# A decoder layer on eight cores: weight requests ordered behind the pieces of x, and the first block's work in halves

## What was changed

The list of steps splits a segment's input products into two halves (`jj` 0 and 1). In the first block the squares and the norm of the next segment stand between the halves of a segment, instead of ahead of both; ScalarE and VectorE do both of their evictions there at the second half. All five segments of x come in quarters, each with a semaphore of its own. GpSimd's requests of the first four weight blocks wait: block 0 for quarter 1 of segment 0, block 1 for quarter 1 of segment 3, blocks 2 and 3 for the last quarter of segment 4. Everything behind the first block is as it was.

```diff
--- before.py
+++ after.py
@@ -73,10 +73,18 @@
         for bi in range(kh // 2):
             for i, s in enumerate(order):
                 if f == 1 and (ti, bi) == (0, 0):
-                    for n in ([0, 1] if i == 0 else [i + 1] if i < 4 else []):
-                        yield ("sq", "f1", n)
-                        yield ("nrm", "f1", n)
-                yield ("in", ti, bi, s)
+
+                    if i == 0:
+                        yield ("sq", "f1", 0)
+                        yield ("nrm", "f1", 0)
+                    yield ("in", ti, bi, s, 0)
+                    if i < 4:
+                        yield ("sq", "f1", i + 1)
+                        yield ("nrm", "f1", i + 1)
+                    yield ("in", ti, bi, s, 1)
+                    continue
+                yield ("in", ti, bi, s, 0)
+                yield ("in", ti, bi, s, 1)
                 if f == 2 and (ti, bi, i) == (0, 0, 0):
                     yield ("nrm", "f2", 0)
             if f == 1 and (ti, bi) == (0, 1):
@@ -343,8 +351,7 @@
     init_in = Tally(sem("dma_init"), 16)
     poolw_in = Tally(sem("dma_poolw"), 16)
     w_in = [Tally(sem(f"dma_w{i}"), 16) for i in range(4)]
-    x0_in = [Tally(sem(f"dma_x0_{i}"), 16) for i in range(4)]
-    x_in = [Tally(sem(f"dma_x{i}"), 16) for i in range(5)]
+    x_in = {(i, q): Tally(sem(f"dma_x{i}_{q}"), 16) for i in range(5) for q in range(4)}
     mem_in = Tally(sem("dma_mem"), 16)
     k_in = [Tally(sem(f"dma_k{i}"), 16) for i in range(2)]
     v_in = [Tally(sem(f"dma_v{i}"), 16) for i in range(2)]
@@ -353,7 +360,7 @@
     st_st = Tally(sem("dma_states_out"), 16)
     y_st = Tally(sem("dma_y_out"), 16)
     tallies = [group, act_out, dve_out, sq_made, act_ln, rstd_made, h_made, act_copy, dve_step, mixed, const_made, kv_made,
-               init_in, poolw_in, mem_in, st_in, kv_st, st_st, y_st] + w_in + x0_in + x_in + k_in + v_in
+               init_in, poolw_in, mem_in, st_in, kv_st, st_st, y_st] + w_in + list(x_in.values()) + k_in + v_in
 
     banks, rstds, sgs = Slots(), Slots(), Slots()
 
@@ -372,7 +379,7 @@
     def x_last(stage, s, o):
 
         if stage == "f1":
-            return (x0_in[o // 2], o // 2) if s == 0 else (x_in[s], s)
+            return x_in[s, o // 2], (s, o // 2)
         return dve_out, {"mi": ("fo", 1, 2, s, o), "xq": ("mo", s, o), "f2": ("xo", s, o), "fin": ("fo", 2, 2, s, o)}[stage]
 
 
@@ -446,11 +453,10 @@
                 elif step[0] == "xv":
                     memory_values()
                 elif step[0] == "in":
-                    _, ti, bi, s = step
-                    for jj in range(2):
-                        jl = bi * 2 + jj
-                        unit(("g", f, ti, jl, s), act_out, B_IN[f, ti, bi], jj * 128, hT, s, (f"f{f}", s))
-                        unit(("u", f, ti, jl, s), dve_out, B_IN[f, ti, bi], 256 + jj * 128, hT, s)
+                    _, ti, bi, s, jj = step
+                    jl = bi * 2 + jj
+                    unit(("g", f, ti, jl, s), act_out, B_IN[f, ti, bi], jj * 128, hT, s, (f"f{f}", s))
+                    unit(("u", f, ti, jl, s), dve_out, B_IN[f, ti, bi], 256 + jj * 128, hT, s)
                 elif step[0] == "fo":
                     out_unit(f, *step[1:])
                 elif step[0] == "fo2":
@@ -624,8 +630,11 @@
                         for mc in range(2):
                             copy_out(Vst[:, mc * 1024 + cb * 512:mc * 1024 + (cb + 1) * 512], bank(("v", mc, cb))[:, :], ("v", mc, cb))
                 elif step[0] == "in":
-                    _, ti, bi, s = step
-                    for jl in (bi * 2, bi * 2 + 1):
+                    _, ti, bi, s, jj = step
+                    if f == 1 and (ti, bi, jj) == (0, 0, 0):
+                        continue
+
+                    for jl in ((0, 1) if f == 1 and (ti, bi) == (0, 0) else (bi * 2 + jj,)):
                         key = ("g", f, ti, jl, s)
                         n = NS[s]
                         i = sgs.next(act, 2, dve_out, ("u", f, ti, jl, s))
@@ -1004,7 +1015,10 @@
                 pool.wait_ge(group, ("sav", i - 2))
             g.dma_start(out=Vb[i % 2], in_=cv_d[i * 128:(i + 1) * 128, :]).then_inc(*v_in[i % 2].mark(i))
 
-        fetch(3)
+
+        for b, (i, q) in ((0, (0, 1)), (1, (3, 1)), (2, (4, 3)), (3, (4, 3))):
+            pool.wait_ge(x_in[i, q], (i, q))
+            fetch(b)
         g.dma_start(out=poolw[:], in_=pool_w[:, :]).then_inc(*poolw_in.mark("poolw"))
         fetch(B_AT["xq"][1])
 
@@ -1034,12 +1048,10 @@
             return (xT[:, k0:k1, C0[i]:C0[i] + NS[i]],
                     x_d[:, 8 * C0[i] + k0 * NS[i]:8 * C0[i] + k1 * NS[i]].rearrange("p (k t) -> p k t", k=k1 - k0))
 
-        for q in range(4):
-            o_, i_ = x_part(0, 2 * q, 2 * q + 2)
-            s.dma_start(out=o_, in_=i_).then_inc(*x0_in[q].mark(q))
-        for i in range(1, 5):
-            o_, i_ = x_part(i, 0, 8)
-            s.dma_start(out=o_, in_=i_).then_inc(*x_in[i].mark(i))
+        for i in range(5):
+            for q in range(4):
+                o_, i_ = x_part(i, 2 * q, 2 * q + 2)
+                s.dma_start(out=o_, in_=i_).then_inc(*x_in[i, q].mark((i, q)))
         s.dma_start(out=memT, in_=mem_d.rearrange("p (k m) -> p k m", k=8)).then_inc(*mem_in.mark("mem"))
         sp.wait_ge(act_out, ("kt", 7))
         s.dma_start(out=nk_p[:, :], in_=Z[:, 2048:4096]).then_inc(*kv_st.mark("k"))
```

## What the kernel has to compute

```python
def _rms(x, g):
    y = x * lax.rsqrt(jnp.mean(x * x, axis=-1, keepdims=True) + EPS)
    return y * g

def _swiglu_half(x, g, w_in, w_out):
    h = _rms(x, g)
    gate, up = jnp.split(h @ w_in, 2, axis=-1)
    return x + 0.5 * ((jax.nn.silu(gate) * up) @ w_out)

def _layer(x, ...):
    x = _swiglu_half(x, g_ffn1, w_ffn1_in, w_ffn1_out)      # the opening, where the change acts
    ...                                                     # mixing and its projection, cross attention
    x = _swiglu_half(x, g_ffn2, w_ffn2_in, w_ffn2_out)
    return x, new_pool, new_conv
```

## Where the time went without the edit

| | |
|---|---|
| median of 3 runs | 1465.15 us (1463.84 to 1465.67) |
| profiled execution: its own time / span of the slowest core | 1466.04 us / 1464.5 us |
| PE busy | 1384.6 us (95%) |
| DVE / ACT busy | 573.5 us (39%) / 375.7 us (26%) |
| chain that ended last: PE / DMA xT<-x | 85% / 3% |
| granted TensorE clock, mean of the core | 0.992 |
| spans of the eight cores | 1457.2 to 1464.5 us |

### Profiler output for the unedited kernel

The page is one execution under the profiler, slowest core; times in us unless marked ns, Lnnn a source line. Parts: engine busy times, 40 slices in busy tenths (PEclk is TensorE's granted clock), DMA queues, the critical chain, the costliest instruction groups (busy, mean ns, idle before and its releaser), DMA issues.

```text
span 1464.5 us, 21516 instructions; the slowest of 8 cores (1457.2 to 1464.5 us)
## 1 busy us (share of the span) xinstructions
PE 1384.6 (95%) x7948; PEld 737.4 (50%) x7948; DVE 573.5 (39%) x1021; ACT 375.7 (26%) x719; POOL 43.1 (3%) x85
## 2 busy tenths in 40 slices
PE   0799999999999999799999989999999999999996
PEld 0345555555555554445555655555555555555553
DVE  0432532224222256676663235642342224322265
ACT  1633011110111134443334444331101110011132
POOL 0000000000000000000100111000000000000000
PEclk9999999999999999999999999999999999999998
DMA  9611172130721303000725697122122111311024
GB/s 162 223 22 30 30 128 45 30 58 1 133 40 30 58 17 58 16 1 15 123 37 100 117 149 127 29 51 50 30 42 46 29 30 30 58 30 30 0 96 149
DMA packets 25699, 89.74 MB, mean 61 GB/s; under 512 B 3584, under 2 KB 14976, under 8 KB 19584
## 3 DMA queue, kind: packets, MB, share of 16 engines
q0 software_dynamic: 11664, 66.20, 26.2%
q1 hardware_dynamic: 13360, 22.12, 4.6%
q10 hardware_dynamic: 576, 0.07, 0.0%
HBM read 142.97 MB, written 11.60 MB: 106 GB/s over the span
## 4 chain that ended last, share of the span: by engine, by line
PE 85%; DVE 5%; DMA 4%; ACT 2%; issue 2%; DVEq 0%; SPq 0%; ACTq 0%; POOL 0%; POOLq 0%
PE ps L404 79%; DMA xT<-x 3%; PE ps L393 2%; DVE Z L899 2%; DMA Z<-cv 1%; DVE sq L872 1%; DVE hT L774 1%; ACT sq L590 1%; PE ps L499 1%; PE ps L510 1%; DVE xT L774 1%; DVE Z L861 0%; PE ps L422 0%; PE ps L433 0%; PE ps L491 0%
## 5 line engine op out<-in xcount | busy, mean ns | idle before, releaser
L404 PE MATMUL ps<-hT,wsl 128*128 128x440 bf16 (+1 forms) x4800 | 898.2, 348 | 2.4 <-DMA wsl<-wts 1.6
L404 PEld LDWEIGHTS ps<-hT,wsl 128*128 128x128 bf16 x4800 | 469.7, 98 | 417.0 <-issue 10.2
L404 PE MATMUL ps<-U,wsl 128*128 128x440 bf16 (+1 forms) x2080 | 385.6, 347 | 0.0
L837 DVE TENSOR_TENSOR U<-ps,sg 128x440 bf16<-128x440 f32 (+1 forms) x220 | 134.1, 612 | 479.9 <-PE ps L404 477.0
L404 PEld LDWEIGHTS ps<-U,wsl 128*128 128x128 bf16 x2080 | 203.5, 98 | 178.8
L633 ACT ACTIVATE sg<-ps 128x440 f32<-128x440 f32 (+1 forms) x220 | 117.2, 533 | 599.3 <-PE ps L404 595.9
L795 DVE SCALAR_TENSOR_TENSOR xT<-ps,xT 128x440 f32<-128x440 f32 (+1 forms) x240 | 143.6, 610 | 137.1 <-PE ps L404 136.6
L774 DVE SCALAR_TENSOR_TENSOR hT<-xT,gains_sb,rstd 128x440 bf16<-128x440 f32 (+1 forms) x160 | 95.0, 667 | 101.5 <-ACT rstd L607 101.5
L590 ACT ACTIVATE sq<-xT 128x880 bf16<-128x880 f32 (+1 forms) x100 | 88.9, 921 | 127.2 <-DVE xT L795 56.9
L393 PE MATMUL ps<-sq,ones 128*128 128x440 bf16 (+2 forms) x208 | 47.7, 359 | 48.5 <-ACT sq L590 47.9
L994 POOL DMA_DIRECT2D wsl<-wts x48 | 25.5, 532 | 1144.2 <-PE ps L404 1005.3
(11 more groups left out here) (62 smaller groups left out, 317.4 us busy)
## 6 DMA issues: line engine op xcount, KB each, us to landing
wsl<-wts POOLq DMA_DIRECT2D x44, 1024.0 KB, 9.7
Z<-ck POOLq DMA_DIRECT2D x16, 512.0 KB, 6.7
Z<-cv POOLq DMA_DIRECT2D x16, 512.0 KB, 8.7
xT<-x SPq DMA_DIRECT2D x4, 1760.0 KB, 33.4
y<-xT SPq DMA_DIRECT2D x8, 880.0 KB, 3.9
wsl<-wts POOLq DMA_DIRECT2D x4, 768.0 KB, 7.4
xT<-x SPq DMA_DIRECT2D x4, 416.0 KB, 14.6
y<-xT SPq DMA_DIRECT2D x2, 832.0 KB, 3.7
```

The lines of the kernel that those rows point to most:

```text
L404: ins = t.matmul(b[:, 0:n], lhsT=wsl[blk % 4][:, k * 512 + col:k * 512 + col + 128], rhs=rhs[:, k, C0[s]:C0[s] + n], start=(k == 0), stop= ...
L837: v.tensor_tensor(out=U[:, jl, c0:c0 + n], in0=bank(key)[:, 0:n], in1=sg[sgs.index.get(key, 0)][:, 0:n], op=ALU.mult).then_inc(*dve_out.ma ...
```

## Expected

The opening was taken as bound by DMA, then a chain over five row segments: last root at 23 + 33 = 56 us instead of 77.67, 21.7 earlier. So 1465.15 - 21 = 1444 us, range 1438 to 1452.

## On the chip

Run time stayed within half a per cent, down by 0.49%.

The changed kernel takes 1456.66 us (median of 20 runs) against 1465.94 for the kernel before: ratio 0.9951, 95% interval 0.993 to 0.9973. By the medians it is faster by about 9 us (the interval allows 4 to 10), less than half of the 21 us that were forecast.

A forecast was written before the change was run, and what follows sets the result against it.

The forecast's parts named there:

- the first root: In the opening, the root of segment 1 can start near 23 us, after half of segment 0's products and segment 1's sums.
- x and block 0 come in early: Opening transfers: with weight requests held back, segment 0 of x is in at about 9 us, weight block 0 at about 17.
- The strongest rival of the forecast: Opening: x, queued first, starves block 0 until 28 us; it lands near 40; about 1467 us; slower given 0.02.
- Segment 0 is in at 9 us and normed by 16, block 0 has the rings almost for itself and lands at 17, and the root of segment 1 can start at 23: Opening, up to segment 1's root: 832 KB at 322 GB/s gives about 9 us; the root can start near 23.
- the forecast's chain: Opening, per segment: 2.7 us table load, logarithm and exponential, 4.8 scaling, some 3.4 products and sums, together about 10.9 us.
- The chain's period grows from 9.07 to 10.9 us: Opening: sums of the next segment wait for the current segment's first half and its norm, about 10.9 us instead of 9.07.
- Three such periods follow each other, at unchanged product times: Opening, from segment 1's root to the last: three periods, 33 us, put the last root at 56 us instead of 77.67.
- The gain should reach the end: Behind the opening TensorE is full, so the gain carries through to the end: 1465.15 - 21 = 1444 us.
- the forecast's lead: End of the opening's chain: the last root comes at 56 us instead of 77.67, 21.7 us earlier.
- The longer chain: Opening: the longer period returns 5.5 us, already counted in the 21.7 us by which the last root comes earlier.

## Review

### Why the prediction was wrong: the clock was not in the sum, and the first root was put too early

The change has two parts with opposite signs. Holding back the weight requests and ordering x is worth 22.1 us by itself (1443.38 us against 1465.51 on the same chip). Putting the next segment's sums between the halves of a segment's products costs 13.3 us by itself (1478.85 us), 12.6 us on top of the new transfers. Together they give the 9 us that were measured, where 21 were forecast.

- **x and block 0 come in early.** Right in kind and the source of the gain: the first product starts at 21.9 us instead of 49.1. The strongest rival of the forecast, that x would hold block 0 back until about 40 us, did not happen.
- **Segment 0 is in at 9 us and normed by 16, block 0 has the rings almost for itself and lands at 17, and the root of segment 1 can start at 23.** These terms were mis-sized. The 9 us counted 832 KB, two quarters of x (128 x 832 values in f32, 416 KB each), though three stand behind the first. The last quarter was squared at 12.2 us, and the norm ended at 20.2. Block 0 was requested at 8.7 us, x kept 60% of the DMA engines beside it, and it landed after 12.9 us, so the first product started at 21.9. The first sixteen products then took 5.7 us, where the eighteen behind the sums took 3.6; the profile shows the granted clock at 1.00 for both, so why they were slow stays open. So the root started at 29.4 on core 2, 6.4 us late; 1.3 us of that are no loss, since this root needs no table load, which the forecast's chain counts.
- **The chain's period grows from 9.07 to 10.9 us.** Right: 11.19 us wherever TensorE's granted clock stayed at 1.00. The sums now wait for the products right ahead of them, and those for a norm that VectorE makes in 4.8 us. With useless products in TensorE's waits, which held the clock (1449.7 us), the new order still costs 6.3 us against the new transfers alone (1443.4 us). It is not the period alone: of the 7.2 us by which the last root is later on the slowest cores (62.5 us for 55.3), 2.5 are there at the first root (30.2 for 27.7), whose sums now stand behind products that wait for block 0.
- **Three such periods follow each other, at unchanged product times.** This is the step that failed in kind. While TensorE waits for the norm it does two products in every 1.2 us, with waits of 0.6 to 1.2 us between. On the slow cores the granted clock fell there, to 0.79 and 0.69 on average over 40 to 60 and 60 to 80 us, that is, for part of the time from 2.4 to 1.2 GHz; ten products took 3.8 us for 2.0, and the period 13.6 us for 11.2. In the kernel before, the sums and the whole list of a segment's products stood in that place, TensorE's waits were at most 0.3 us long from 56 to 84 us, and the clock stayed at 1.00. Filling the waits with useless products held the clock at 1.00 on all cores and brought the time from 1455.9 to 1449.7 us: 6.3 us are the clock's price.
- **The gain should reach the end.** Right: what the opening gains stays. At the sums of the memory rows the slow core was 8.8 us ahead of the kernel before, and the whole kernel 9.3.
- **The slowest core counts.** The falls differ from core to core. In one execution of the changed kernel a core with one fall summed the memory rows at 104.7 us and one with three at 110.7; 6 of the 11 us between their spans (1443.4 and 1454.5) are there by then, the rest comes later. That nearly every execution has a core with three long falls is inferred from the times: of 24 executions one took less than 1453.8 us.

Where the forecast's lead went can be added up on core 2. The last root was to come 21.7 us earlier than before; the memory rows, further on, came 8.8 us earlier, so 12.9 are missing. The two periods with a fall took 13.57 and 13.61 us instead of 11.19, and the stretch behind the last root, where the clock fell a third time, 44.29 where the kernel before took 41.84: together 7.2 us for the clock. The first root accounts for 5.1 us and the period, 11.19 for 10.9, for the last 0.6.

So the main cause of the shortfall is the clock that fell in TensorE's short waits, 6.3 us by the kernels' times, which the forecast had at nothing; the second is the first root, put some 5 us too early. The longer chain also takes back part of the transfers' 22.1 us, but that was in the sum.

The Trainium skill (TensorE: Matmul & The Clock Gate, A second HAM failure mode: psum-queue depth-cycling) describes a kernel in which short idles between groups of matmuls come often enough that the clock swings between its two levels. The trace agrees in kind, though the waits here are for VectorE: no wait in these stretches was longer than 1.2 us, and the clock fell. What decides on which core it falls, and in which period, no run here shows.

### What to carry to other kernels

A step put between two halves of work so that "something else can run meanwhile" has to be read along the chain: here it made the sums wait for products whose norm had only just been started, where before they stood ahead of those products and TensorE waited for the squares alone. Where a product is fed tile by tile by a slower engine, count a second price beside the waits, that of the clock, and look at all cores for it, since the slowest sets the time. Order transfers by first use, and test such a change apart from any change of the instruction order that comes with it.

### What was not expected of the hardware

The granted clock fell in stretches in which TensorE was never idle for more than 1.2 us at a time, and it did so with DMA engines busy (share 0.91) and idle (0.00) alike. Three extra products of 0.24 us each ahead of each pair were enough to keep it up, and cost no time.
